# Mixture of experts, combination of the expert rows: the last expert's rows brought to their tokens by products on chip, the others' rows gathered during the last expert

## The edit

The weights of the combination are made before and right behind the loop instead of after the last store: the exponentials move ahead of the loop (with them the shift on VectorE), the rest to VectorE's first instructions behind the loop. VectorE also computes which visit is the last and which token has a row in it; from this come two sets of weights: `w_early` (zero where the row belongs to the last visit) and `last_sel`, a 264 x 96 selection that holds the weight of a token at the place of its row in the last visit. SyncE, when 32 halves of the last visit are used and the store of the visit before has landed, sends two DMAs of 64 bytes whose arrival releases the six gathers; they go to places 0 and 3 of the ring. The last visit's output is no longer stored: ScalarE copies it from PSUM to `y_out` in two halves, TensorE transposes the selection, VectorE copies that back, and six float32 products (96 rows, 512 columns each) put the weighted rows by token into PSUM, from where VectorE adds them. The sums are kept in `x_tok`.

```diff
-        wab = part(earena, RB + 20, 3, 2)
+        wab = part(earena, RB + 20, 2, 3)
...
+        last_sel = part(earena, 8480, 3, C)
+        last_turned = earena[0:C, 8768:8768 + NT]
...
-        ya = part(ring, 0, 3, D)
-        yb = part(ring, 3072, 3, D)
-        yf = part(ring, 6144, 3, D)
-        ysq = part(ring, 9216, D)
+        ya = part(ring, MOE_SLOT[14 % RING] * PIECE, 3, D)
+        yb = part(ring, MOE_SLOT[15 % RING] * PIECE, 3, D)
+        yf = x_tok
...
@@ SyncE, behind the loads of the weights
+            sp.wait_ge(last_ok, 1)
+            last = sp.value_load(last_visit[0:1, 0:1], min_val=NE - 1, max_val=ROUNDS * NE - 1)
+            sp.wait_ge(w_used, last * NHALF + (HSLOTS + 32))
+            sp.dma_start(marks[0:1, 0:16], ins["consts"][0:1, 0:16]).then_inc(w_seen, 16)
+            sp.wait_ge(y_store, last * 16 + 32)
+            sp.dma_start(marks[0:1, 16:32], ins["consts"][0:1, 0:16]).then_inc(w_seen, 16)
@@ GpSimd, ahead of the gathers
-            pool.wait_ge(all_stored, 1)
+            pool.wait_ge(w_seen, 32)
@@ ScalarE, ahead of the loop
+            act.wait_ge(e_in, 1)
+            for t in range(3):
+                i = A.activation(top2[:, t, :], top2[:, t, :], ACT.Exp, scale=rstd_tok[:, t:t + 1])
+            i.then_inc(e_ok, 1)
@@ ScalarE, behind the loop
-            store_y(rounds * NE)
-            act.wait_ge(y_store, rounds * (16 * NE) + 32)
-            A.copy(frs[:, 0:1], rounds_f[:, 0:1]).then_inc(all_stored, 1)
-            act.wait_ge(e_in, 1)
-            for t in range(3):
-                i = A.activation(top2[:, t, :], top2[:, t, :], ACT.Exp, scale=rstd_tok[:, t:t + 1])
-            i.then_inc(e_ok, 1)
+            act.wait_ge(w_used, rounds * (NE * NHALF) + HSLOTS)
+            act.wait_ge(y_store, rounds * (16 * NE) + 16)
+            for q in range(2):
+                A.copy(y_out[0:C, 512 * q:512 * q + 512], ps[0:C, 4 + q, :]).then_inc(y_last_ok, 1)
...
@@ VectorE, ahead of the loop
+            V.tensor_tensor(top2, m8[:, :, 0:2], m8[:, :, 0:1].to_broadcast([P, 3, 2]), ALU.subtract).then_inc(e_in, 1)
...
+            link(V.tensor_tensor(last_row[:, 0:1], rounds_f[:, 1:2], rounds_f[:, 2:3], ALU.add))
+            V.tensor_scalar(last_visit, last_row[:, 0:1], float(NE), -1.0, ALU.mult, ALU.add).then_inc(last_ok, 1)
@@ VectorE, behind the loop
+            def early(t):
+                m = P if t < 2 else NS
+                dve.wait_ge(ya_in[t], 32)
+                for w, y in enumerate((ya, yb)):
+                    link(V.scalar_tensor_tensor(out=yf[0:m, t, :], in0=y[0:m, t, :], scalar=w_early[0:m, w, t:t + 1],
+                                                in1=yf[0:m, t, :], op0=ALU.mult, op1=ALU.add))
+            def late(t):
+                m = P if t < 2 else NS
+                dve.wait_ge(last_full, t + 1)
+                V.tensor_tensor(yf[0:m, t, :].rearrange("p (a n) -> p a n", a=2), yf[0:m, t, :].rearrange("p (a n) -> p a n", a=2),
+                                ps[0:m, 2 * t:2 * t + 2, :] if t < 2 else ps[0:m, 6:8, :], ALU.add).then_inc(fin_in, 1)
+            def final(t):
+                m = P if t < 2 else NS
+                dve.wait_ge(fin_std, t + 1)
+                link(V.reciprocal(frs[0:m, t:t + 1], fsum[0:m, t:t + 1]))
+                V.scalar_tensor_tensor(out=yf[0:m, t, :], in0=yf[0:m, t, :], scalar=frs[0:m, t:t + 1],
+                                       in1=gfin[0:m, :], op0=ALU.mult, op1=ALU.mult).then_inc(fin_ok, 1)
+            V.tensor_copy(row_g, rowi)
             dve.wait_ge(e_ok, 1)
-            link(V.reduce_sum(wsum, top2, AX.X))
-            link(V.reciprocal(wsum, wsum))
-            link(V.tensor_tensor(wab, top2, wsum.unsqueeze(2).to_broadcast([P, 3, 2]), ALU.mult))
-            for t in range(4):
-                if t < 3:
-                    m = P if t < 2 else NS
-                    dve.wait_ge(ya_in[t], 32)
-                    link(V.scalar_tensor_tensor(out=yf[0:m, t, :], in0=ya[0:m, t, :], scalar=wab[0:m, t, 0:1],
-                                                in1=x_tok[0:m, t, :], op0=ALU.mult, op1=ALU.add))
-                    V.scalar_tensor_tensor(out=yf[0:m, t, :], in0=yb[0:m, t, :], scalar=wab[0:m, t, 1:2],
-                                           in1=yf[0:m, t, :], op0=ALU.mult, op1=ALU.add).then_inc(fin_in, 1)
-                if t:
-                    ...
+            link(V.tensor_tensor(wsum, top2[:, :, 0], top2[:, :, 1], ALU.add))
+            V.reciprocal(wsum, wsum)
+            link(V.tensor_scalar(last_row[:, 1:2], last_row[:, 0:1], float(NE * C), None, ALU.mult))
+            V.tensor_tensor(wab, top2.rearrange("p t w -> p w t"), wsum.unsqueeze(1).to_broadcast([P, 2, 3]), ALU.mult)
+            V.tensor_scalar(in_last, row_g, last_row[:, 1:2], None, ALU.is_ge)
+            link(V.tensor_scalar(at_last, row_g, last_row[:, 1:2], 1.0, ALU.subtract, ALU.add))
+            V.tensor_tensor(w_last, wab, in_last, ALU.mult)
+            link(V.tensor_tensor(at_last, at_last, in_last, ALU.mult))
+            V.tensor_tensor(w_early, wab, w_last, ALU.subtract)
+            V.tensor_tensor(w_slot, w_last[:, 0, :], w_last[:, 1, :], ALU.add)
+            link(V.tensor_tensor(pos_slot, at_last[:, 0, :], at_last[:, 1, :], ALU.add))
+            for t in range(3):
+                m = P if t < 2 else NS
+                i = V.tensor_scalar(last_sel[0:m, t, :], cc("slot")[0:m], pos_slot[0:m, t:t + 1], w_slot[0:m, t:t + 1],
+                                    ALU.is_equal, ALU.mult)
+            i.then_inc(last_sel_ok, 1)
+            early(0)
+            dve.wait_ge(last_sel_full, 1)
+            V.tensor_copy(last_turned, ps[0:C, 6, 0:NT]).then_inc(last_turned_ok, 1)
+            early(1)
+            late(0)
+            early(2)
+            late(1)
+            final(0)
+            late(2)
+            final(1)
+            final(2)
@@ TensorE, behind the loop
+            pe.wait_ge(last_sel_ok, 1)
+            pe.wait_ge(xe_ok, rounds * (2 * NE) + 2)
+            for t in range(3):
+                m = P if t < 2 else NS
+                i = nc.tensor.transpose(ps[0:C, 6, P * t:P * t + m], last_sel[0:m, t, :], ident[0:m, 0:m])
+            i.then_inc(last_sel_full, 1)
+            pe.wait_ge(last_turned_ok, 1)
+            for t in range(3):
+                m = P if t < 2 else NS
+                for q in range(2):
+                    pe.wait_ge(y_last_ok, q + 1)
+                    i = mm(ps[0:m, (2 * t if t < 2 else 6) + q, :], last_turned[:, P * t:P * t + m],
+                           y_out[0:C, 512 * q:512 * q + 512])
+                i.then_inc(last_full, 1)
```

More of the change, by code:

```diff
@@ L432, in hybrid_step @@
         wsum = part(earena, RB + 16, 3)
-        wab = part(earena, RB + 20, 3, 2)
+        wab = part(earena, RB + 20, 2, 3)
+        row_g = part(earena, RB + 370, 2, 3)
+        last_row = part(earena, RB + 376, 2)
+        in_last = part(earena, RB + 380, 2, 3)
+        w_last = part(earena, RB + 388, 2, 3)
+        w_early = part(earena, RB + 394, 2, 3)
+        at_last = part(earena, RB + 400, 2, 3)
+        w_slot = part(earena, RB + 408, 3)
+        pos_slot = part(earena, RB + 412, 3)
+        last_visit = earena[:, RB + 416:RB + 417].bitcast(I32)
+        marks = part(earena, RB + 418, 32)
+        last_sel = part(earena, 8480, 3, C)
+        last_turned = earena[0:C, 8768:8768 + NT]
         rounds_f = part(earena, RB + 28, 3)
@@ L535, in hybrid_step @@
         zero_stored = sem("zeros_stored")
-        all_stored = sem("all_y_stored")
+        w_seen = sem("last_places_free")
+        last_ok = sem("last_visit_known")
+        last_sel_ok = sem("last_selection_ready")
+        last_sel_full = sem("last_selection_turned")
+        last_turned_ok = sem("last_selection_copied")
+        y_last_ok = sem("last_y_copied")
+        last_full = sem("last_y_by_token")
         ya_in = [sem(f"rows_gathered{t}") for t in range(3)]
@@ L1190, in _ @@
                 act.wait_ge(fin_in, t + 1)
-                A.activation(ysq[0:m, :], yf[0:m, t, :], ACT.Square, accum_out=fsum[0:m, t:t + 1]).then_inc(fin_sq, 1)
+                A.activation(h_tok[0:m, t, :], yf[0:m, t, :], ACT.Square, accum_out=fsum[0:m, t:t + 1]).then_inc(fin_sq, 1)
                 act.wait_ge(fin_sq, t + 1)
@@ L1702, in _ @@
                             x_low(i + 1, 1)
-            V.tensor_tensor(top2, m8[:, :, 0:2], m8[:, :, 0:1].to_broadcast([P, 3, 2]), ALU.subtract).then_inc(e_in, 1)
-            dve.wait_ge(e_ok, 1)
-            link(V.reduce_sum(wsum, top2, AX.X))
-            link(V.reciprocal(wsum, wsum))
-            link(V.tensor_tensor(wab, top2, wsum.unsqueeze(2).to_broadcast([P, 3, 2]), ALU.mult))
-            for t in range(4):
-                if t < 3:
-                    m = P if t < 2 else NS
-                    dve.wait_ge(ya_in[t], 32)
-                    link(V.scalar_tensor_tensor(out=yf[0:m, t, :], in0=ya[0:m, t, :], scalar=wab[0:m, t, 0:1],
```

(4 more changed lines are left out.)

## What the kernel has to compute

```python
def moe_swiglu(h, router, wg, wu, wd):
    probs = jax.nn.softmax((h @ router).astype(F32), axis=-1)
    vals, idx = lax.top_k(probs, TOP_K)
    vals = vals / jnp.sum(vals, axis=-1, keepdims=True)
    combine = jnp.sum(jax.nn.one_hot(idx, N_EXPERTS, dtype=F32) * vals[..., None], axis=-2)
    out = jnp.zeros(h.shape, F32)
    for e in range(N_EXPERTS):
        out = out + combine[..., e:e + 1] * swiglu(h, wg[e], wu[e], wd[e]).astype(F32)
    return out.astype(h.dtype)
...
            x = x + moe_swiglu(h, moe_router[j], moe_w_gate[j], moe_w_up[j], moe_w_down[j])
    return rmsnorm(x, final_norm_g), jnp.stack(new_ret), jnp.stack(new_hg)
```

## Where the time went without the edit

| | us |
|---|---|
| median of three runs | 1814.52 (1813.11 to 1817.56) |
| the profiled execution's own time | 1817.31 |
| its span in the trace | 1815.5 |
| PE busy | 1708.8 (94%) |
| DVE busy | 1303.7 (72%) |
| ACT busy | 1101.4 (61%) |
| POOL busy | 77.2 (4%) |

### Profiler output for the unedited kernel

The page is one execution under the profiler, slowest core; times in us unless marked ns, Lnnn a source line. Parts: engine busy times, 40 slices in busy tenths (PEclk is TensorE's granted clock), DMA queues, the critical chain, the costliest instruction groups (busy, mean ns, idle before and its releaser), DMA issues.

```text
span 1815.5 us, 24718 instructions
## 1 busy us (share of the span) xinstructions
PE 1708.8 (94%) x9761; PEld 1362.5 (75%) x9761; DVE 1303.7 (72%) x1200; ACT 1101.4 (61%) x1059; POOL 77.2 (4%) x102
## 2 busy tenths in 40 slices
PE   6999988899998989878999999999999999999993
PEld 6888868799998988666777777777777777777772
DVE  5566555555546974428888888888888888888885
ACT  4444533544345555225777777787777777877773
POOL 1022220000000010010000000000000000000001
PEclk9999999899999989878999999999999999999997
DMA  8578887455463542348999999999999999999962
GB/s 313 192 260 288 298 306 263 136 175 177 142 230 103 172 145 82 140 162 347 365 361 391 368 371 378 364 387 364 360 389 368 370 380 356 386 370 365 391 231 80
DMA packets 165924, 514.12 MB, mean 283 GB/s; under 512 B 5753, under 2 KB 57153, under 8 KB 158561
## 3 DMA queue, kind: packets, MB, share of 16 engines
q1 hardware_dynamic: 146144, 446.85, 66.5%
q0 software_dynamic: 15696, 57.84, 9.1%
q10 hardware_dynamic: 4016, 8.49, 1.3%
HBM read 472.30 MB, written 40.86 MB: 283 GB/s over the span
## 4 chain that ended last, share of the span: by engine, by line
issue 56%; PE 28%; DVE 7%; ACT 2%; DMA 2%; POOL 1%; POOLq 0%; DVEq 0%; ACTq 0%
PE ps L1740 27%; ACT ring_low_parts L926 1%; DVE ring L1320 1%; PE ps L1881 1%; DVE ring_low_parts L1269 1%; DVE ring L1528 1%; DMA ring<-in_state_retention 1%; DMA ring<-in_state_hgrn 1%; DVE ring L1497 0%; DVE arena L1514 0%; DVE ring L1496 0%; DMA ring<-y_scr,expert_arena 0%; POOL y_scr L860 0%; DVE arena L1448 0%; DVE ring L1469 0%
## 5 line engine op out<-in xcount | busy, mean ns | idle before, releaser
L1685 DVE TENSOR_TENSOR ring_low_parts<-ring,expert_weights_high 128x2048 fp32r<-128x2048 f32 x336 | 761.7, 2289 | 133.8 <-ACT expert_weights_high L1140 132.6
L1140 ACT CAST expert_weights_high<-ring 128x2048 fp32r<-128x2048 f32 x336 | 639.6, 1914 | 211.0 <-PE ps L1740 201.1
L1740 PE MATMUL ps<-expert_weights_high,expert_x_parts 128*96 128x512 f32 x1792 | 453.6, 395 | 14.0 <-DVE expert_x_parts L1663 14.0
L1740 PEld LDWEIGHTS ps<-expert_weights_high,expert_x_parts 128*96 128x96 f32 x1792 | 288.6, 162 | 136.5 <-issue 14.2
L1269 DVE TENSOR_TENSOR ring_low_parts<-ring,ring_low_parts 128x1024 fp32r<-128x1024 f32 (+2 forms) x180 | 207.4, 1164 | 168.3 <-ACT ring_low_parts L926 167.1
L1740 PE MATMUL ps<-normed_high,ring_low_parts 128*128 128x264 f32 x1344 | 269.3, 292 | 10.8 <-DVE normed_low L1263 9.8
L926 ACT CAST ring_low_parts<-ring 128x1024 fp32r<-128x1024 f32 (+2 forms) x180 | 179.7, 999 | 153.5 <-PE ps L1740 153.5
L1740 PE MATMUL ps<-ring_low_parts,expert_x_parts 128*96 128x512 f32 x896 | 244.0, 394 | 0.0
L1740 PEld LDWEIGHTS ps<-normed_high,ring_low_parts 128*128 128x128 f32 x1344 | 218.6, 192 | 13.9 <-issue 10.9
L1740 PE MATMUL ps<-expert_weights_high,hide_parts 128*96 128x512 f32 x896 | 226.2, 394 | 0.0
L1740 PEld LDWEIGHTS ps<-ring_low_parts,expert_x_parts 128*96 128x96 f32 x896 | 144.6, 161 | 63.3
(11 more groups left out here) (249 smaller groups left out, 1306.7 us busy)
## 6 DMA issues: line engine op xcount, KB each, us to landing
ring<-in_moe_w_gate SPq DMA_DIRECT2D x56, 2048.0 KB, 7.8
ring<-in_moe_w_up SPq DMA_DIRECT2D x56, 2048.0 KB, 8.5
ring<-in_moe_w_down SPq DMA_DIRECT2D x56, 2048.0 KB, 7.5
ring<-in_ret_w_in SPq DMA_DIRECT2D x8, 2048.0 KB, 12.4
ring<-in_state_retention POOLq DMA_DIRECT2D x32, 512.0 KB, 7.9
out_ret_s<-ring POOLq DMA_DIRECT2D x32, 512.0 KB, 5.0
ring<-in_hg_w_in SPq DMA_DIRECT2D x8, 2048.0 KB, 8.0
ring<-in_ffn_w_gate SPq DMA_DIRECT2D x11, 1024.0 KB, 5.5
```

Source lines behind the costliest of these rows:

```text
L1140: A.copy(half_hi(g), half_raw(g)).then_inc(w_hi_ok, 1)
L1685: V.tensor_tensor(half_lo(g), half_raw(g), half_hi(g).bitcast(F32), ALU.subtract)\
L1740: return nc.tensor.matmul(out, lhsT, rhs, start=first, stop=last)
```

## Measured

The kernel now needs 0.52% less time.

| | before | after |
|---|---|---|
| median of six runs | 1816.20 (1813.11 to 1820.39) | 1806.04 (1805.32 to 1810.52) |
| ratio, after to before | | 0.9948, 95% interval 0.9932 to 0.9964 |
| span of the profiled execution | 1815.5 | 1804.2 |
| end of TensorE's last product of the loop | 1787.83 | 1786.66 |
| end of VectorE's last scaling | 1812.40 | 1801.09 |

A forecast was written before the change was run, and what follows sets the result against it. The prediction took a chain behind the last visit as the bound, then VectorE working serially from 1784.0: terms stated as 19.5 us, ending at 1803.4, about 9 us gained. It forecast 1805.5 us, range 1802.5 to 1809.5.

The forecast's parts named there:

- a chain behind the last visit: Behind the last visit: no throughput bound; TensorE's last product, copy, store, release and gather precede VectorE's first sum at 1799.36.
- the gap of 11.5 us: Between TensorE's last product (1787.83) and VectorE's first sum (1799.36): holds no VectorE arithmetic, and the change takes it away.
- The gathers cost nothing in the loop: In the last visit: all gathered rows should lie in the ring well before 1784, with the loop staying as it is.
- the last third of the visit: Inside the last visit: the gathers can start when TensorE enters this part, about 1758.
- The way to no gain at all that it feared: Gathers and extra table load disturb the loop, or code behind it starts late: 1815 us; within 0.3% given 0.09.
- VectorE sets the new end: Behind the loop: VectorE's operations run serially from 1784.0 and sum to 19.5 us, last scaling ending at 1803.4.
- The products are off the path: Behind the loop: TensorE's products start about 1790, first pair ends near 1791.8, during VectorE's second pair of sums.
- The row that it was taken from: Profile row for the products' size: 264 float32 columns kept TensorE busy 0.39 us, so 512 take about 0.8.
- The sum's terms: VectorE's work from 1784.0: 3.1 weights and selection, 7.8 sums, 0.4 copy, 3.6 additions, 4.5 finals, 0.2 last root.
- The weights and the selection: VectorE's first work from 1784.0: a dozen tiny operations at 0.2 us and three of 96 columns, together 3.1 us.
- The pairs of sums: VectorE behind the weights: six sums of gathered rows at 1.3 us, 7.8 us in all.
- what follows an addition: VectorE's tail: three additions from PSUM were set at 1.2 us each, 3.6 us in all.

## Afterwards

### Why the prediction was right

The main cause: VectorE's first sum of gathered rows no longer waits for a store and a gather. Before, TensorE's last product of the loop ended at 1787.83 and VectorE summed from 1799.36, 11.5 us behind it; after, the last product ends at 1786.66 and VectorE sums from 1785.01, 1.7 us ahead of that end. So the sums start 13.2 us earlier. From the first sum to the last scaling it then takes 16.08 us instead of 13.04, mainly for the additions of the last expert's part, and 10.1 us are left as gain.

Three things have to come together for it. The gathers run during the last visit: with their release put behind the loop and all else kept, the kernel took 1817.13 us, 1.0006 (0.9994 to 1.0018) of the kernel before. The products let them run there, as the last expert's rows no longer pass through HBM; what this alone saves at the first sum, 3.0 us (it came 8.5 behind the loop with the late release, 11.5 before), is no more than the additional work behind it costs. And the exponentials are out of the way: with these alone put back behind the loop, the kernel took 1814.24 us, 0.9989 (0.9977 to 1.0) of the kernel before, so the gathers' lead without them was worth some 2 us. The shares can't be added up, since with either the lead or the early exponentials missing most of the gain is missing.

- **What bounds the end before.** The prediction read the end as a chain behind the last visit and not as throughput. That held: the part behind the loop shrank from 24.57 to 14.43 us. It also read the gap of 11.5 us, a copy, a store, a release and a gather, as one without arithmetic of VectorE, and here it overlooked rows of the kernel before:

```profile
1787.95 1.01 ACT L1154 COPY cst<-ps 96x1024 f32<-96x1024 f32 x1 [5.14 <-PE ps L1740]
...
1792.17 0.19 ACT L1182 COPY expert_arena<-expert_arena 128x1 f32<-128x1 f32 x1 [3.22 <-DMA y_scr<-cst]
1792.38 1.28 ACT L1185 ACT_TABLE_LOAD   x1
...
1793.68 0.67 ACT L1185 ACTIVATE expert_arena<-expert_arena 128x2 f32<-128x2 f32 x3
...
1794.38 0.16 DVE L1707 TENSOR_REDUCE expert_arena<-expert_arena 128x3 f32<-128x6 f32 x1 [10.38 <-ACT expert_arena L1185]
1794.58 0.18 DVE L1708 RECIPROCAL expert_arena<-expert_arena 128x3 f32<-128x3 f32 x1
1794.79 0.17 DVE L1709 TENSOR_TENSOR expert_arena<-expert_arena 128x6 f32<-128x6 f32 x1
```

The weights of the combination were made inside the gap, ready at 1794.96 and 4.4 us before the gathered rows came. They cost nothing there only because the gather took longer.
- **The size, and some luck.** The predicted time was 1805.5 for a measured median of 1806.04. Two misses nearly cancel in it: with three more executions the kernel before stands at 1816.20 and not at the 1814.52 that the prediction started from, 1.7 us more, and the part behind the loop lost 10.1 us and not 9. The gain is the fairer comparison: 9 us predicted, 9.4 measured (6.5 to 12.4).
- **The gathers cost nothing in the loop.** The prediction said that they would be done well before VectorE needs them. They were issued between 1758.81 and 1771.15, their last bytes moved before 1773, and VectorE, which summed from 1785.01, did not wait for them. What it calls the last third of the visit is its last 10 of 42 halves, 29.88 us with and without the gathers. The way to no gain at all that it feared, a loop disturbed by the gathers or by the extra table load ahead of it, did not come about: from the store ahead of the loop to the loop's last product it is 990.42 us in both traces, and the table load and the exponentials now lie in that stretch.
- **VectorE sets the new end.** It summed VectorE's operations one after the other. With the last expert's additions and everything that feeds them left out, the end moved 4.35 us nearer to the loop's, about the 4.1 of VectorE's work that was removed, and not 5.5 or more as if the copies and products set it. But it is nearly shared: with the third tile's two sums, 2.58 us, taken from VectorE the end moved by 0.85 only, since VectorE then waits 1.50 us for ScalarE's first root. The prediction did not look at that chain; counting VectorE alone was enough by luck, with about 0.9 us to spare.
- **The products are off the path.** The prediction had them start about 2.2 us behind the loop (1790) and the first pair end 4.0 behind it (1791.8), while VectorE is in its second pair of sums. They started 1.5 behind it (1788.12), and the first addition starts right behind the second pair of sums, at 1790.61, without a wait. The six products took 5.52 us, 0.92 each, where 0.8 had been set. That size came out near by luck. The row that it was taken from, 0.39 us busy for 264 float32 columns, counts instructions, and a float32 product is two of them: 24 instructions for 12 products there, 12 for the six products of 512 columns here, each about 0.43 us behind the one before. Read by products, that row gives 0.78 us for 264 columns and 1.5 for 512. And the 0.92 holds only at a granted clock of 1.00: with a pause of 11.29 us ahead of them the six took 7.58 us, and VectorE did wait.
- **The sum's terms.** The terms as listed add up to 19.6 and not 19.5, and so to 1803.6 and not 1803.4. The weights and the selection took 2.3 us (1782.68 to 1785.01) where 3.1 had been set: small operations that don't wait for the one before follow it within 0.07 to 0.13 us and not within 0.2. The pairs of sums took 2.6 each, as set; what follows an addition starts 1.13 to 1.14 us behind the addition's start, where 1.2 had been set. The end came 14.43 us behind the loop, 1.1 less than the sum as stated, which has 15.6 (1787.83 to 1803.4).
- **The exponentials moved ahead of the loop** entered the sum only as something that is no longer there. The gain needs it: with the exponentials put back behind the copies of the last output, the kernel took 1814.24 us, 8.2 more than the changed kernel. Before, the same 2 us (a table load of 1.28 and 0.67 of exponentials) cost nothing, because the gather was under way meanwhile; without the gather nothing covers them, and the weights and all of VectorE's sums wait for them.

### What to carry to other kernels

When the last stage of a loop ends in a round trip through HBM (store, wait, gather), look for what of the gather does not need the last trip's data, start that inside the last trip, and bring the last trip's part over on chip: here that started the sums 13.2 us earlier for 3.0 us of extra work behind them, while the on-chip path without the lead gained nothing. When a long wait is removed, look for everything that it used to cover (here a table load and the exponentials) and move that out of the tail as well. Lay the tail out so that TensorE's pause before its last products stays short. Before adding up one engine's work as the new tail, follow the second engine's chain too; here it was under 1 us behind.

### What the runs showed of the hardware that was not expected

- **Behind a long pause TensorE's last products ran at the low clock.** With the gathers released behind the loop it idled for 11.29 us, and with the exponentials behind the loop it did nothing for 8.6 us but three transposes of 0.83 us together. In both it was granted 0.50 when its last products began, and the six took 7.58 and 7.54 us, against 5.52 at a granted clock of 1.00 behind a pause of 1.10 us.
- **The gathers were issued further apart in the last visit than behind the loop.** In the last visit, with VectorE subtracting weights, the starts of the six gathers lie 1.31, 2.24, 2.75, 1.24 and 2.79 us apart; behind the loop with VectorE idle (with the release put there) the starts lie 1.19 to 1.30 apart. Three lines of the changed kernel's timeline show one of the long ones:

```profile
1761.70 2.29 DVE L1714 TENSOR_TENSOR ring_low_parts<-ring,expert_weights_high 128x2048 fp32r<-128x2048 f32 x1 [0.48 <-ACT expert_weights_high L1169]
...
1762.36 2.44 POOL L892 DMA_INDIRECT ring<-y_scr,expert_arena  x1 [0.31 <-issue]
...
1763.91 1.01 DVE L1706 TENSOR_TENSOR hide_parts<-ps,hide_parts 128x384 fp32r<-128x384 f32 x2
```

The subtraction reads both of its inputs from SBUF, and the gather takes its list of rows from SBUF. The Trainium skill, "SBUF — State Buffer", "Who interferes with whom", says that a VectorE instruction with two SBUF inputs contends with a GpSimd instruction that reads SBUF; the longer spacings fit that, though no run here took the subtraction away to prove it. Running side by side isn't enough for it: the first gather, issued at 1758.81, took 1.00 us although a subtraction started 0.11 us behind it, and the cause stays open. VectorE itself lost nothing that the trace shows, and the last gathered bytes had moved 12 us before its first sum.
